# Low parts of the token sums moved into the first down projection, two weight splits moved to VectorE, quadrant products in plain slot order

### Which function is being tuned?

```python
        h = layer_norm(ALPHA * h + mix, ln_mix_g[layer], ln_mix_b[layer])
        hid = jnp.square(jax.nn.relu(h @ mlp_w_up[layer] + mlp_b_up[layer]))
        h = layer_norm(ALPHA * h + hid @ mlp_w_down[layer] + mlp_b_down[layer],
                       ln_mlp_g[layer], ln_mlp_b[layer])
```

### What does the change do?

Four edits. `QUAD_ORDER` becomes the seven products of slot 0, then of slot 1 and so on, each slot in the order 1, 6, 2, 7, 5, 4, 3; what each product waits for is unchanged, and so is the order on VectorE and ScalarE inside the quadrant stages. The four `x_low` calls of a layer move from `hidden` (ahead of its last piece) into the first four tiles of `residual` for the first down projection. The low parts of the first two weight slots of that down projection go from GpSimd to VectorE (`LOWS_DVE`), one issued in `hidden` ahead of piece 6 and one after the last piece.

```diff
--- before.py
+++ after.py
@@ -58,10 +58,7 @@
 LN_STAGE = ["out_ab", "down03", "out_c", "down13"]
 QUADS = [f"up{layer}{q}" for layer in range(2) for q in range(1, 4)]
 QUAD_SLOTS = [STAGES[name][0] + j for name in QUADS for j in range(4)]
-QUAD_ORDER = [(0, 1), (0, 6), (0, 5), (0, 2), (0, 7),
-              (1, 1), (1, 6), (0, 4), (0, 3), (1, 5), (1, 2), (1, 7),
-              (2, 1), (2, 6), (1, 4), (1, 3), (2, 5), (2, 2), (2, 7),
-              (3, 1), (3, 6), (2, 4), (2, 3), (3, 2), (3, 7), (3, 5), (3, 4), (3, 3)]
+QUAD_ORDER = [(j, m) for j in range(4) for m in (1, 6, 2, 7, 5, 4, 3)]
 QUAD_BANKS = ((4, 5, 6), (7, 2, 3))
 LOW_LN = {STAGES[name][0] + STAGES[name][1] + 2: n for n, name in enumerate(LN_STAGE[:3])}
 HALF_OUT = {0: 0, 2: 4}
@@ -101,8 +98,8 @@
 GLU = STAGES["glu"][0]
 RANK = {GLU: GLU + 1, GLU + 1: GLU}
 G = STAGES["g"][0]
-LOWS_DVE = [*range(1, GLU), GLU + 1, GLU, *[STAGES[f"down0{q}"][0] + j for q in range(1, 4) for j in range(2)],
-            *range(G + 2, G + 6), *[STAGES[f"down1{q}"][0] + j for q in range(1, 4) for j in range(2)]]
+LOWS_DVE = [*range(1, GLU), GLU + 1, GLU, *[STAGES[f"down0{q}"][0] + j for q in range(4) for j in range(2)],
+            *range(G + 2, G + 6), *[STAGES[f"down1{q}"][0] + j for q in range(4) for j in range(2)]]
 LOWS_POOL = [c for c in range(NSLOTS) if c not in LOWS_DVE and c not in QUAD_SLOTS]
 
 
@@ -2469,6 +2466,8 @@
                         hc = cols(name, h[:, t, :])
                         dve.wait_ge(tile_done, t0 + t + 1)
                         TT(hc, hc, dense(name, t), ALU.add).then_inc(emptied_by["dve"], 1)
+                    if q == 0 and t < 4:
+                        x_low(f"up{layer}0", t)
                     if t == 4:
                         quad_sums(k, "s123")
                         quad_sums(k, "s4")
@@ -2676,9 +2675,8 @@
                 for t in range(8):
                     if t == 4:
                         x_sums(name)
-                    if t == 7:
-                        for i in range(4):
-                            x_low(name, i)
+                    if t == 6:
+                        low(STAGES[name][0] + 4)
                     par = (t0 + t) % 2
                     a = flat(name, tmq[:, par, :])
                     r = flat(name, rel[:, t, :] if name[-1] == "0" and t < 4 else tmp[:, par, :])
@@ -2692,6 +2690,7 @@
 
             def mlp(layer):
                 hidden(f"up{layer}0")
+                low(STAGES[f"up{layer}0"][0] + 5)
                 for q in range(3):
                     residual(layer, q)
                     run_quads(f"up{layer}{q + 1}")
```

### What does the profiler show before the change?

One profiled execution on the slowest core, in us unless ns is written; L12 is line 12 of the kernel. 1 busy time (PEld: TensorE's weight loads), 2 busy tenths in 40 slices (PEclk: granted clock), 3 DMA queues, 4 the chain that ended last, 5 costly groups with the idle time before them and its releaser, 6 DMA issues.

```text
span 1371.7 us, 23142 instructions
## 1 busy us (share of the span) xinstructions
PE 1300.3 (95%) x9766; PEld 1185.1 (86%) x9766; DVE 825.2 (60%) x1352; ACT 632.3 (46%) x982; POOL 345.7 (25%) x184
## 2 busy tenths in 40 slices
PE   6999998999799999999999999999997999999996
PEld 5998855999699999999998988877785898998984
DVE  6899544456838357375556456464567483755745
ACT  4334487435336336254365245264352463452634
POOL 1001153355220200201644223114552202011040
PEclk9999999999899999999999999999998999999997
DMA  6221100121122223223211121112211233232211
GB/s 182 93 63 33 64 1 0 62 93 62 62 93 93 93 93 124 92 85 103 93 62 62 62 62 62 62 62 92 92 62 62 94 107 108 93 122 94 93 62 62
DMA packets 109031, 108.35 MB, mean 79 GB/s; under 512 B 8096, under 2 KB 106608, under 8 KB 108928
## 3 DMA queue, kind: packets, MB, share of 16 engines
q1 hardware_dynamic: 108528, 106.77, 24.2%
q10 hardware_dynamic: 400, 0.11, 0.0%
HBM read 104.77 MB, written 2.10 MB: 78 GB/s over the span
## 4 chain that ended last, share of the span: by engine, by line
PE 78%; DVE 12%; ACT 6%; issue 2%; POOL 0%; DMA 0%; DVEq 0%; SPq 0%; ACTq 0%
PE pb L808 41%; PE pb L1011 6%; PE pb L1013 6%; PE pb L1012 6%; DVE hidl L2691 2%; PE pb L974 2%; PE pb L976 2%; PE pb L975 2%; DVE ttl L2455 1%; PE pb L820 1%; PE pb L1248 1%; PE pb L914 1%; PE pb L852 1%; PE pb L915 1%; PE pb L913 1%
## 5 line engine op out<-in xcount | busy, mean ns | idle before, releaser
L669 POOL TENSOR_TENSOR wl<-raw,wh 128x2048 fp32r<-128x2048 f32 x45 | 208.2, 4626 | 705.8 <-ACT wh L1464 705.8
L808 PE MATMUL pb<-hidh,wh 128*128 128x264 f32 (+1 forms) x744 | 200.0, 323 | 20.1 <-DVE hidl L2691 20.1
L808 PE MATMUL pb<-hidl,wh 128*128 128x264 f32 (+1 forms) x744 | 199.1, 322 | 0.0
L808 PE MATMUL pb<-hidh,wl 128*128 128x264 f32 (+1 forms) x744 | 198.7, 322 | 0.0
L1464 ACT ACTIVATE wh<-raw 128x2048 fp32r<-128x2048 f32 x73 | 139.2, 1907 | 88.9 <-DMA raw<-in_mlp_w_down 61.5
L808 PE MATMUL pb<-hh,wh 128*128 128x264 f32 (+1 forms) x584 | 150.1, 318 | 3.4 <-DVE qd L2751 1.6
L808 PEld LDWEIGHTS pb<-hidh,wh 128*128 128x128 f32 x744 | 125.3, 191 | 31.3 <-DVE hidl L2691 21.2
L808 PE MATMUL pb<-hl,wh 128*128 128x264 f32 (+1 forms) x584 | 145.5, 310 | 0.0
L808 PE MATMUL pb<-hh,wl 128*128 128x264 f32 (+1 forms) x584 | 145.5, 310 | 0.0
L808 PEld LDWEIGHTS pb<-hidh,wl 128*128 128x128 f32 x744 | 124.8, 190 | 9.8
L808 PEld LDWEIGHTS pb<-hidl,wh 128*128 128x128 f32 x744 | 124.9, 190 | 9.6
(11 more groups left out here) (471 smaller groups left out, 3281.4 us busy)
## 6 DMA issues: line engine op xcount, KB each, us to landing
raw<-in_mlp_w_up SPq DMA_DIRECT2D x32, 1024.0 KB, 5.3
raw<-in_mlp_w_down SPq DMA_DIRECT2D x32, 1024.0 KB, 5.1
raw<-in_w_in_c SPq DMA_DIRECT2D x16, 1024.0 KB, 5.3
raw<-in_w_in_ab SPq DMA_DIRECT2D x8, 1024.0 KB, 5.5
raw<-in_w_out_ab SPq DMA_DIRECT2D x4, 1024.0 KB, 5.1
raw<-in_w_out_c SPq DMA_DIRECT2D x4, 1024.0 KB, 5.0
x_tok<-in_x SPq DMA_DIRECT2D x2, 1024.0 KB, 7.7
raw<-in_s_w_glu SPq DMA_DIRECT2D x1, 1024.0 KB, 5.3
```

Source lines behind the costliest of these rows:

```text
L669: pool.tensor_tensor(wl[:, c % RING, :], raw[:, c % RING, :], wh[:, c % RING, :].bitcast(F32), ALU.subtract).then_inc(w_lo, 1)
L808: mm = pe.matmul(pb[:, bank + b, 0:z_ - a], lhs, rhs[:, a:z_], start=first and hi and k == 0, stop=last and k == len(todo) - 1)
```

### How long did it take before?

| what | value |
|---|---|
| time, median of 3 runs | 1374.49 us (1369.49 to 1376.38) |
| profiled execution: time, span | 1373.75 us, 1371.7 us |
| TensorE busy (PE) | 1300.3 us, 95% |
| VectorE busy (DVE) | 825.2 us, 60% |
| ScalarE busy (ACT) | 632.3 us, 46% |
| GpSimd busy (POOL) | 345.7 us, 25% |
| mean granted TensorE clock | 0.979 |
| chain that ended last | PE 78%, DVE 12%, ACT 6%, issue 2% |
| TensorE idle in L808 until `hidl` of L2691 | 20.1 us |

### What was expected?

TensorE was taken to bound both changed places. From 1374.5 us, a gain of 24 us and a cost of about 33 us over six quadrant stages gave 1383 us, range 1368 to 1397, with 0.58 for slower.

### Did it help?

The kernel now needs 1.2% more time.

The changed kernel takes 1389.62 us (median of 4 runs, 1387.99 to 1390.95); the kernel before, 1371.99 us beside it. The ratio is 1.0125 (95% interval 1.009 to 1.0159): 1.25% slower, 17.6 us by the medians. The profiled execution's span is 1388.5 us, that of before 1371.7.

What follows compares the result with a forecast made beforehand.

Steps and rivals of the forecast that it cites:

- Gain: two waits of 10 us and 2 us of half clock behind each: Start of each layer's first down projection: TensorE's 10.03 us wait and some 2 us of halved clock go, about 24 us.
- The last hidden piece a microsecond ahead of its use: First down projection: with the low parts moved, the last hidden piece is ready about a microsecond before TensorE asks for it.
- Waits of 2.4 us in the second and third slot: Quadrant stages: TensorE waits 6.5 + 0.3 - 4.4 = 2.4 us in each for the add before product 4.
- The 0.3 us allowed for signalling: Quadrant stages: about 0.3 us of signalling, counted within each 2.4 us wait of TensorE.
- 0.4 us in the fourth slot: Quadrant stages: TensorE waits about 0.4 us there, as VectorE has only one split between the two adds.
- The clock: Quadrant stages: if the short waits also lower the clock, some 15 us more, outside the 1383 us sum.
- VectorE's long stretch overlaps with products better than I count: Quadrant stages, strongest other way: waits of 1 us each, the 24 us mostly whole, about 1362 us; chance of faster 0.15.

### Why it came out slower, and where the prediction was right and wrong

**The main cause.** The plain order of the quadrant products costs about 41 us and the moved work gives back about 24 (spans of the profiled executions: 1388.5 us with both, 1347.5 with the moved work under the old order, 1371.7 before). In TensorE's plain order only three products (2, 7 and 5, 4.4 us) lie between product 6 and product 4 of a slot, but in VectorE's program, which the change left as it was in these stages, the add after product 7, which product 4 needs, stands behind the split work of a later slot and starts 5.9 us after the add of product 6. TensorE waits 2.2 us for it in two of four slots of each of six stages: 26.2 us in 12 waits. With the plain order as the only edit the kernel took 1416.87 us beside 1369.47, with the same 12 waits; with the old order and all the moved work it took 1348.84. With the plain order and all the moved work kept, and the add after product 7 alone put ahead of most of the later splits, it took 1364.54 us, and 12 waits of up to 1.1 us for the next add, after product 5, had come up. With both adds put ahead, the waits for VectorE were gone and the kernel took 1354.45 us. So all but some 5 us of the loss is the plain order together with the place of two adds in VectorE's own queue; neither the order as such nor VectorE's load, which is the same, makes the waits.

**The direction and the terms.** The prediction put 24 us on the gain and 33 us on the order, 1383 us in all; 1389.6 was measured, inside its range of 1368 to 1397. The net loss was put at 9 us and is 17.6. The sum started from 1374.5 us, where the kernel before took 1371.99 beside the changed one; by this 2.5 us the total came nearer than its terms.

- *Gain: two waits of 10 us and 2 us of half clock behind each.* Right. Both waits are gone, and the first two evictions of the down projection are 5.88 us apart where they were 7.80. The span fell by 24.2 us with the moves alone, the median by 20.6 (the profiled execution of the kernel before, 1373.75 us, is one of its longer ones).
- *The last hidden piece a microsecond ahead of its use.* Right: it ends at 356.5 us and TensorE does not stop. In the kernel before, TensorE was 5.3 us into the down projection when it had to stop for this piece; here it has come that far at 357.7 us. The reason had a second half which the prediction did not price by itself: VectorE's work on two SBUF inputs stood still beside GpSimd's split. With the low parts of the token sums moved but both splits left on GpSimd, one multiply of VectorE, 0.70 us elsewhere, took 5.03 us beside a split of 4.56 us, TensorE still waited 5.35 us in layer 0, and the kernel took 1358.83 us, against 1348.84 with the splits moved too. The Trainium skill, page "SBUF — State Buffer", section "SBUF: two separate sides", says that VectorE and GpSimd have one pair of ports in common and that an instruction which holds it keeps it to its end; by that rule, the trace agrees.
- *Waits of 2.4 us in the second and third slot.* Right in place and nearly in size. The profile shows 2.16 us of idle time, and slots 12.6 us apart instead of 10.22: 2.4 us each. The 0.3 us allowed for signalling were too much (0.14 us from the end of the add at 432.38 to the matmul at 432.52), and the 0.2 us by which a slot grows beyond the idle time had no term, so the 2.4 is in part luck. That the 0.2 us are TensorE's restart is likely, as the first matmul behind the wait is recorded at 0.36 us where the others take 0.28, but no run tried it. Twelve such slots make 29 us.
- *0.4 us in the fourth slot.* Wrong: no such wait shows. In `up01` the add ended at 442.90 us and product 4 began at 443.05, right behind product 5.
- *The clock.* This is the mis-sized term. The sum held nothing for it; "if the short waits also lower the clock, some 15 us more" stood beside it. The clock did fall to 1.2 GHz behind seven of the twelve waits (all those of `up02`, `up03` and `up12`, one of `up11`): such slots are 14.1 to 14.2 us long in layer 0 where those with the same wait at full clock are 12.6. That is 1.5 us each, 11 us, and together 29 + 11 = 40 us. When the waits were cut to at most 1.6 us, by making the add after product 7 one operation earlier, the clock fell behind none of them, and 14 us by the ratios (17.6 by the spans) went for 7.3 us of waiting.
- *The order without any wait.* The prediction had no term for it. With both adds early the plain order is still 4.8 us longer by the spans than the old order with the same moves; 1.6 of this is one fall of the clock in the layer norm behind the last down projection of layer 0. So the order cost 40 us and about 4.5 more, 44 us, counted from the start of layer 0's first down projection. The spans show only 41 of it, as the profiled execution of the changed kernel was 3.1 us ahead of that of the moves alone already in the layer norm before this MLP, where no edit acts (first the changed kernel, then the moves alone):

```profile
301.35 0.36 PE L911 MATMUL pb<-hh,wh 128*128 128x264 f32 x1 [1.99 <-ACT hh L1800]
```

```profile
304.45 0.36 PE L914 MATMUL pb<-hh,wh 128*128 128x264 f32 x1 [2.01 <-ACT hh L1803]
```

- *"VectorE's long stretch overlaps with products better than I count"*, the way to the faster side, did not happen: VectorE works through the 5.9 us between the two adds without a wait, and nothing of them runs earlier.

**What stays open.** The plain order with both adds early still has a span 4.8 us over that of the moves alone; about 2 us are 0.2 to 0.4 us in each stage and 1.6 us the fall of the clock in the layer norm, the rest is not settled. Why the clock fell behind some 2 us waits and not behind others was not tried. The wait of 1.99 us in that layer norm is in all eight profiled executions; the clock fell behind it in the five under the plain order and in none of the three under the old one. Whether the order decides this is not shown: one execution of each kernel was profiled.

### What carries over to other kernels?

Two engines that feed each other have two orders. Whoever changes the order on one must walk the other's queue for each result that is waited for: what stands ahead of it there, and how much work of the first engine now lies in between. Moving one add ahead only uncovers the next in the queue; move every result that the waiting engine will ask for in that stretch. And count a wait of about 2 us on TensorE as more than itself: here 2.16 us of idle time made a slot 2.4 us longer, and 1.5 us more where the clock fell, behind seven waits of twelve.

### What did the runs show of the hardware that I had not expected?

Twelve waits of TensorE of about 2.2 us in stages that were busy otherwise brought the clock to 1.2 GHz behind seven, and with the plain order alone (1416.87 us) behind ten of its twelve; twelve waits of at most 1.6 us left it at 2.4 GHz. The same wait of 1.99 us in the same layer norm left it with the moves under the old order (the stretch behind it 9.8 us long, granted clock 1.00) and lowered it with both adds early under the plain one (11.4 us, 0.72 in the 6 us around and behind the wait). A multiply of VectorE that reads one tensor in both operands (5.03 us instead of 0.70) is held up by GpSimd's split as much as a subtraction of two tensors (5.10 us instead of 0.71 in the kernel before, beside a split of 4.62).
